# A two-block decoder with routed experts: gates and overflow list behind the 0/1 matrix, identity products on TensorE before it

**Profiler page.** How to read it: one execution, slowest core, us unless ns; L and a number is a source line. 1 busy time by engine, 2 the same in 40 slices (tenths; PEclk the granted TensorE clock), 3 DMA queues, 4 the chain that set the end, 5 groups by cost and what they waited for, 6 DMA issues and landing times. The chain is left out here.

```text
span 2937.6 us, 37772 instructions
## 1 busy us (share of the span) xinstructions
PE 2634.0 (90%) x15472; PEld 1431.2 (49%) x15472; DVE 777.9 (26%) x1711; ACT 541.1 (18%) x1278; POOL 486.3 (17%) x710
## 2 busy tenths in 40 slices
PE   8997899988769999999699999949999879999994
PEld 4654445445564444565455555524455445444441
DVE  2305111334321132240411111120346241211112
ACT  2105011322230111340100010021244210100100
POOL 2616110043300122360000000020235100000001
PEclk9997998998769999998799999979999789999997
DMA  5211003111001231020899999962010069999996
GB/s 182 74 58 43 29 32 116 40 39 43 32 2 37 86 110 58 23 88 0 307 411 411 411 411 411 411 249 69 1 59 31 28 235 409 411 411 411 411 411 248
DMA packets 180274, 532.34 MB, mean 181 GB/s; under 512 B 21361, under 2 KB 31473, under 8 KB 180145
## 3 DMA queue, kind: packets, MB, share of 16 engines
q1 hardware_dynamic: 167536, 505.22, 44.4%
q10 hardware_dynamic: 10240, 16.79, 1.6%
q0 software_dynamic: 2368, 8.52, 0.8%
HBM read 507.26 MB, written 23.10 MB: 181 GB/s over the span
## 5 line engine op out<-in xcount | busy, mean ns | idle before, releaser
L335 PE MATMUL psum<-weight_ring,hidden_T 128*128 128x512 f32 (+3 forms) x1664 | 657.7, 553 | 4.5 <-PEq L444 1.6
L335 PEld LDWEIGHTS psum<-weight_ring,hidden_T 128*128 128x128 f32 x1664 | 315.0, 196 | 319.2 <-issue 254.4
L2748 PE MATMUL psum<-hidden_T,arena 128*128 128x128 f32 x2304 | 288.8, 281 | 21.5 <-DVE hidden_T L2743 21.5
L2748 PEld LDWEIGHTS psum<-hidden_T,arena 128*128 128x128 f32 x2304 | 271.9, 195 | 70.8 <-issue 48.7
L2759 PE MATMUL psum<-arena,hidden_T 128*64 128x512 f32 x1344 | 295.7, 592 | 0.0
L2771 PE MATMUL psum<-weight_ring,hidden_T 128*64 128x512 f32 x1024 | 238.1, 607 | 39.4 <-DMA weight_ring<-in_moe_w_down 38.5
L2995 POOL DMA_INDIRECT arena<-expert_rows_out,arena x18 | 19.6, 1086 | 1085.8 <-issue 547.2
L2759 PEld LDWEIGHTS psum<-arena,hidden_T 128*64 128x64 f32 x1344 | 100.1, 137 | 188.3 <-issue 188.3
L2759 PE MATMUL psum<-weight_ring,hidden_T 128*64 128x512 f32 x704 | 155.0, 593 | 0.0
L2771 PEld LDWEIGHTS psum<-weight_ring,hidden_T 128*64 128x64 f32 x1024 | 71.6, 139 | 159.4 <-issue 137.6
L335 PE MATMUL psum<-weight_ring,arena 128*128 128x512 f32 (+2 forms) x320 | 123.3, 528 | 11.8 <-PEq L1072 10.8
(11 more groups left out here) (515 smaller groups left out, 2873.2 us busy)
## 6 DMA issues: line engine op xcount, KB each, us to landing
arena<-in_moe_w_up SPq DMA_DIRECT2D x84, 2048.0 KB, 24.1
weight_ring<-in_moe_w_down SPq DMA_DIRECT2D x64, 2048.0 KB, 24.0
weight_ring<-in_moe_w_up SPq DMA_DIRECT2D x44, 2048.0 KB, 23.3
expert_rows_out<-arena ACTq DMA_DIRECT2D x128, 128.0 KB, 5.5
weight_ring<-in_hg_w_in SPq DMA_DIRECT2D x8, 2048.0 KB, 10.1
weight_ring<-in_ev_w_in SPq DMA_DIRECT2D x8, 1536.0 KB, 7.0
weight_ring<-in_fox_w_in SPq DMA_DIRECT2D x6, 2048.0 KB, 8.0
weight_ring<-in_od_w_in SPq DMA_DIRECT2D x5, 2048.0 KB, 8.1
```

Of the source, the lines that this page charges most:

```text
L335: last = nc.tensor.matmul(out, l, r, start=i == 0, stop=i == len(left) - 1)
L2748: last = nc.tensor.matmul(g.psum[:, c // 4, (c % 4) * P:(c % 4 + 1) * P], keep[:, i, c * P:(c + 1) * P], row[:, i, :], start=i == 0, stop= ...
```

**Timings so far.**

| what | value |
|---|---|
| time, median of 3 (lowest to highest) | 2943.74 us (2935.26 to 2947.82) |
| profiled execution: its own time; span | 2939.39 us; 2937.6 us |
| busy over the span: PE, DVE, ACT, POOL | 90%, 26%, 18%, 17% |
| first expert layer: last product before the idle stretch ends; first pick; first `place` | 1414.50; 1433.74; 1441.33 |
| second expert layer: the same three | 2385.99; 2403.90; 2410.23 |
| TensorE's wait for `w_down`, from 1425 to 2250; from 2398 to the end | 6.1 us in 5 waits; 32.4 us in 21 waits |
| DMA in 1500 to 1550; in 1445 to 1454; in 2417 to 2420 | 410 GB/s; 0; 10 GB/s |

**Computes.**

```python
def hier_moe(h, w_grp, b_grp, w_rt, b_rt, w_up, w_down):
    xt = h.reshape(n_tok, dm)
    g_prob = jax.nn.softmax((xt @ w_grp).astype(jnp.float32) + b_grp.astype(jnp.float32), axis=-1)
    g_gate, g_idx = lax.top_k(g_prob, 1)
    e_logit = ((xt @ w_rt).astype(jnp.float32) + b_rt.astype(jnp.float32)).reshape(
        n_tok, N_GROUPS, EXPERTS_PER_GROUP)
    e_logit = jnp.take_along_axis(e_logit, g_idx[:, :, None], axis=1)[:, 0]
    e_val, e_idx = lax.top_k(e_logit, TOP_K)
    gate = jax.nn.softmax(e_val, axis=-1) * g_gate
    expert = (g_idx * EXPERTS_PER_GROUP + e_idx).reshape(-1)
...
    def expert_block(args):
        xb, e = args
        gate_up = xb @ w_up[e]
        a, u = jnp.split(gate_up, 2, axis=-1)
        return (jax.nn.silu(a) * u) @ w_down[e]
...
    y = y_pad.reshape(rows, dm)[dest] * w_sorted[:, None].astype(h.dtype)
    return jnp.zeros_like(xt).at[tok].add(y).reshape(bsz, length, dm)
```

**Modification.** The gates and the overflow list leave the end of `stage_route`; a function computes them, with the same operations, in `stage_experts`, on VectorE behind the second pair of matches. The clearing of the two result buffers is cut to one column and put behind the first 0/1 matrix. TensorE gets 18 more float32 products, identity (128x128) by 128x512, whose result in PSUM nothing reads: 8 before it waits for the assignments, 6 behind the counts, and 4 before it waits for the first 0/1 matrix. Two buffers move to other places in SBUF.

```diff
@@ -334,6 +334,12 @@
     for i, (l, r) in enumerate(zip(left, right)):
         last = nc.tensor.matmul(out, l, r, start=i == 0, stop=i == len(left) - 1)
     return last
+
+
+def keep_busy(nc, out, left, right, times):
+
+    for _ in range(times):
+        nc.tensor.matmul(out, left, right, start=True, stop=True)
 
 
 def rows_by_weights(g, pe, out, t, chunk, kchunks=KD, src=None):
@@ -2422,8 +2428,8 @@
     weights = ExpertWeights(g, layer)
     router = Router(g, layer)
     tiles = XT if layer else ALLT
-    stage_route(g, tiles, g.gain(4 + layer), keep, router, weights, gw, dest, slot, over)
-    stage_experts(g, layer, tiles, keep, slot, over, weights)
+    gates_and_overflow = stage_route(g, tiles, g.gain(4 + layer), keep, router, weights, gw, dest, slot, over)
+    stage_experts(g, layer, tiles, keep, slot, over, weights, gates_and_overflow)
     g.top = 5 * D + 64
     if layer:
         stage_combine_store(g, tiles, gw, dest)
@@ -2452,7 +2458,7 @@
     one = g.take(NEXP)
     gs, ge, goh = g.take(T, GROUPS), g.take(T, GROUPS), g.take(T, GROUPS)
     gm, gsum = g.take(T), g.take(T)
-    pick = g.take(T, NEXP)
+    pick = runs.rearrange("p e t -> p (e t)")[:, 0:T * NEXP].rearrange("p (t e) -> p t e", t=T)
     el, e2 = g.take(T, EPG), g.take(T, EPG)
     o1, o2 = g.take(T, EPG), g.take(T, EPG)
     m1, m2, ex, den, idx = (g.take(T) for _ in range(5))
@@ -2529,11 +2535,13 @@
             turn_back(0)
             turn_back(1)
 
+            keep_busy(nc, g.psum[:, 3, :], g.c("identity"), keep[:, 1, 0:512], 8)
             pe.wait_ge(*counted.at(1))
             nc.tensor.matmul(C_by_expert, g.c("before"), by_expert, start=True, stop=False)
             pe.wait_ge(*counted.at(2))
             nc.tensor.matmul(cnt, ones, runs[:, :, len(TILES) - 1], start=True, stop=True).then_inc(*counts_ready.up())
             nc.tensor.matmul(C_by_expert[:, :, 1:], ones, runs[:, :, 0:len(TILES) - 1], start=False, stop=True).then_inc(*counts_ready.up())
+            keep_busy(nc, g.psum[:, 3, :], g.c("identity"), keep[:, 1, 0:512], 6)
 
         @block.scalar
         def _(act):
@@ -2687,30 +2695,32 @@
             step()
             v.tensor_copy(dest[:, :, lo_t:], lo).then_inc(*placed.up())
             v.tensor_copy(slot[:, :, 0:T], lo).then_inc(*placed.up())
-
-            dve.wait_ge(*gate_exp.at(2))
-            v.tensor_reduce(gsum, ge, AX.X, ALU.add).then_inc(*chain.up())
-            step()
-            STT(den, ex, 1.0, gsum, ALU.add, ALU.mult).then_inc(*chain.up())
-            step()
-            v.reciprocal(gw[:, 0, lo_t:], den).then_inc(*chain.up())
-            step()
-            TT(gw[:, 1, lo_t:], gw[:, 0, lo_t:], ex, ALU.mult).then_inc(*chain.up())
-            bo = big.rearrange("p (j e) -> p j e", j=OVER)
-            TT(bo, inc.unsqueeze(1).to_broadcast([P, OVER, NEXP]), g.c("overs").unsqueeze(2).to_broadcast([P, OVER, NEXP]), ALU.is_le).then_inc(*chain.up())
-            step()
-            v.tensor_reduce(ovf[:, 0:OVER], bo, AX.X, ALU.add).then_inc(*chain.up())
-            step()
-            TS(ovf[:, 0:OVER], ovf[:, 0:OVER], float(NEXP - 1), None, ALU.min).then_inc(*chain.up())
-            v.tensor_copy(ovf[:, OVER:], inc[:, NEXP - 1:]).then_inc(*chain.up())
-            step()
-            v.tensor_copy(over, ovf).then_inc(*placed.up())
-            dve.wait_ge(*placed.at(3))
-    g.top = mark
-
-
-
-def stage_experts(g, layer, tiles, keep, slot, over, weights):
+            dve.wait_ge(*placed.at(2))
+
+    def gates_and_overflow(dve, late):
+
+        nc.vector.tensor_reduce(gsum, ge, AX.X, ALU.add).then_inc(*late.up())
+        dve.wait_ge(*late.last())
+        nc.vector.scalar_tensor_tensor(den, ex, 1.0, gsum, ALU.add, ALU.mult).then_inc(*late.up())
+        dve.wait_ge(*late.last())
+        nc.vector.reciprocal(gw[:, 0, lo_t:], den).then_inc(*late.up())
+        dve.wait_ge(*late.last())
+        nc.vector.tensor_tensor(gw[:, 1, lo_t:], gw[:, 0, lo_t:], ex, ALU.mult).then_inc(*late.up())
+        bo = big.rearrange("p (j e) -> p j e", j=OVER)
+        nc.vector.tensor_tensor(bo, inc.unsqueeze(1).to_broadcast([P, OVER, NEXP]), g.c("overs").unsqueeze(2).to_broadcast([P, OVER, NEXP]), ALU.is_le).then_inc(*late.up())
+        dve.wait_ge(*late.last())
+        nc.vector.tensor_reduce(ovf[:, 0:OVER], bo, AX.X, ALU.add).then_inc(*late.up())
+        dve.wait_ge(*late.last())
+        nc.vector.tensor_scalar(ovf[:, 0:OVER], ovf[:, 0:OVER], float(NEXP - 1), None, ALU.min).then_inc(*late.up())
+        nc.vector.tensor_copy(ovf[:, OVER:], inc[:, NEXP - 1:]).then_inc(*late.up())
+        dve.wait_ge(*late.last())
+        nc.vector.tensor_copy(over, ovf).then_inc(*late.up())
+        dve.wait_ge(*late.last())
+
+    return gates_and_overflow
+
+
+def stage_experts(g, layer, tiles, keep, slot, over, weights, gates_and_overflow):
 
 
     nc = g.nc
@@ -2728,7 +2738,8 @@
     xT = flat[:, 0:2 * 512].rearrange("p (a k r) -> p a k r", a=2, k=4)
     row, match0, match1 = (flat[:, 1024 + 640 * n:1024 + 640 * n + T * P].rearrange("p (t r) -> p t r", t=T) for n in range(3))
     s, act_, aT = flat[:, 2944:3200], flat[:, 3200:3456], flat[:, 3456:3712].rearrange("p (j r) -> p j r", j=2)
-    y = [g.take(512), g.take(512)]
+    y = [flat[:, 3712:4224], g.take(512)]
+    late = g.sig("vector_step")
     yr = g.a["y_rows"]
     numbers = g.c("slots").unsqueeze(1).to_broadcast([P, T, P])
     of = [slot[:, k, 0:T].unsqueeze(2).to_broadcast([P, T, P]) for k in range(2)]
@@ -2822,6 +2833,7 @@
                 pe.wait_ge(dn_in[n].sem, 16 * turn_down + (dn_in[n].base + 16))
                 tensor_down(n, n).then_inc(dn_ready.sem, 1)
 
+            keep_busy(nc, g.psum[:, 3, :], g.c("identity"), keep[:, 1, 0:512], 4)
             pe.wait_ge(onehot.sem, onehot.base + 1)
             for n in range(2):
                 pick(range(4 * n, 4 * n + 4)).then_inc(turned[n].sem, 1)
@@ -2847,9 +2859,6 @@
 
         @block.vector
         def _(dve):
-            for n in range(2):
-                nc.vector.memset(y[n], 0.0).then_inc(y_free[n].sem, 1)
-
             def matches(p):
                 for k, out in enumerate((match0, match1)):
                     match(k, out).then_inc(matched.sem, 1)
@@ -2860,7 +2869,10 @@
             join().then_inc(onehot.sem, 1)
             dve.wait_ge(onehot.sem, onehot.base + 1)
             dve.wait_ge(stepped.sem, stepped.base + 1)
+            for n in range(2):
+                nc.vector.memset(y[n][:, 0:1], 0.0).then_inc(y_free[n].sem, 1)
             matches(1)
+            gates_and_overflow(dve, late)
             for n in range(2):
                 dve.wait_ge(turned[n].sem, turned[n].base + 1)
                 place(n).then_inc(placed[n].sem, 1)
```

**Outcome.** The edit hardly moved the run time (-0.41%).

| what | before | after |
|---|---|---|
| time, median of 20 | 2935.68 us | 2926.28 us |
| ratio after to before (95% interval) | | 0.9959 (0.9945 to 0.9974) |
| profiled execution: time; span | 2939.39; 2937.6 us | 2934.87; 2932.9 us |
| first expert layer: turn-back to first pick; to first up product | 20.54; 32.49 us | 17.92; 26.95 us |
| second expert layer: the same | 18.99; 28.78 us | 18.91; 26.14 us |

The kernel became faster by 0.41%, 12.0 us of 2935.68, with an interval of 7.6 to 16.1 us. It is a small gain, but clear of noise. The medians differ by less, 9.40 us: the twenty times of the kernel before fall into two bunches, twelve from 2929.44 to 2935.70 us and eight from 2943.59 to 2950.94, and the median lies at the upper edge of the first.

A forecast was written before the change was run, and what follows sets the result against it. The prediction took VectorE's lone chain, then TensorE's own identity products, to bound the first picks, with TensorE or the weight stream limiting the expert loop; 5.1 plus 3.4 us gave 8.5, from 2943.7 to 2935.2 us, range 2926 to 2943.

The forecast's parts named there:

- the level that the sum started from: Whole kernel: the time before the change was taken as 2943.7 us, from which the gain of 8.5 us was subtracted.
- the start of the second layer's picks: Second expert layer: TensorE free at 2386.0, so picks start at 2403.3 rather than 2403.9 us.
- a microsecond gained before the first picks reaches the end: Both expert layers: time gained before the first picks reaches the end, whether TensorE or the weight stream limits the loop.
- to hide in VectorE's wait for the picks: First layer, VectorE: gates and overflow list return behind the second pair of matches, where it idles 5.85 us.
- the 18 products to hold the clock at 1.00: TensorE before the picks: identity products keep the clock at 1.00, not 0.50; 8, 6 and 4 take 7.0, 5.2, 3.5 us.
- way to slower: Both layers: clock falls, 18 products take 31 us against a wait of 19, picks some 15 us later, 2974 us; slower 0.06.
- TensorE's own products as the limit of the first picks: First layer: the identity products, counting and stage change set first picks at 1431.8, not 1433.74, 1.9 us earlier.
- First layer, forecast 5.1 us: First expert layer: picks start 1.9 us earlier and the first 20 take 3.2 us less, a gain of 5.1 us.
- Second layer, forecast 3.4 us: Second expert layer: picks start at 2403.3 rather than 2403.9 and the first 16 save 2.8 us, together 3.4 us.
- The verdict: Whole kernel: 0.29% gain, within half a per cent; chances 0.81 within 0.5%, 0.13 faster by over 0.5%, 0.06 slower.

**Why the kernel became faster, and where the prediction missed.**

Words used here: "picks" are the products that gather the rows of an expert pair, "turn-back" is the start of the product that turns the router's logits back, ahead of TensorE's idle stretch, and the stretches compared run from there to the first up product of the layer.

The main cause: in both expert layers the first up product comes earlier, by 5.54 us in the first and 2.64 us in the second, 8.18 us together. Most of it is the shorter chain on VectorE. With only the gates, the overflow list and the clearing moved, the two stretches shrank by 5.90 us, and the timed ratio was 0.9967 (0.9944 to 0.9990). With only the 18 identity products added they shrank by 1.21 us, at 0.9987 (0.9964 to 1.0010). The two together give 1.07 us more than their sum. The traces show what differs: ahead of the last burst of the first layer TensorE paused 2.41 us with the products alone, after which the clock fell, and 0.30 us in the changed kernel, where it did not. On top of the shorter chain the products gave 2.08 us in the first layer and 0.20 in the second; the timed runs are too coarse to show this share.

Two steps of the prediction failed. The larger is the level that the sum started from. It took 2943.7 us, a median of three executions, for the time of the kernel before; twenty gave 2935.68, 8.1 us lower, and that is most of the 8.9 us by which the forecast 2935.2 lies above the measured 2926.28. In the mechanism, the step that failed is the start of the second layer's picks. The prediction let the next stage begin 0.6 us after TensorE's last product and left out SyncE, which was still issuing a weight load: the picks came 0.08 us earlier, not 0.6.

Point by point:

- The prediction held that a microsecond gained before the first picks reaches the end. Right for the change itself: from the second layer's first up product to the end both kernels took 523.91 us, and in the first layer the next weight load was issued 34.26 us after the turn-back of the logits, not 39.80, the whole 5.54 us earlier. Of the gain from issuing SyncE's last load later, though, only 0.5 of 1.2 us reached the end.
- It expected the gates and the overflow list, moved behind the second pair of matches, to hide in VectorE's wait for the picks. Right: in the first layer they ended at 1435.81 us of the trace and VectorE still waited 1.43 us, in the second 1.23 us.
- It expected the 18 products to hold the clock at 1.00. Right in the changed kernel: 1.00 in every stretch of both layers from the turn-back to the first up product, and 16 records in 7.11 us against 7.0 forecast. Its way to slower, a clock that falls in spite of them, did not come: the longest pause between the bursts was 1.50 us. In the kernel with the products alone it came in part: TensorE paused 2.41 us, the clock went to 0.50, and four products took 5.37 us instead of 3.67. The price of that way, some 15 us in each layer, was set a little high for the first: its own terms (31.3 us of products, 1.0 of counting, 0.6 between stages) give 13.7 us there and 15.0 in the second.
- It named TensorE's own products as the limit of the first picks. Right: they began 1.0 us after the matrix was ready in the first layer, and with two products fewer in the last burst TensorE waited for the matrix instead, and the two stretches were 0.85 and 1.02 us shorter.
- First layer, forecast 5.1 us, measured 5.54: the picks started 2.62 us earlier (forecast 1.9) and ran 2.92 us faster (3.2). The start came sooner because counting took 0.7 us, not 1.0, and the change of stage 0.3 us of TensorE's time, not 0.6.
- Second layer, forecast 3.4 us, measured 2.64. The picks ran 2.56 us faster (forecast 2.8), and started 0.08 us earlier (0.6). SyncE's last weight issue ran until 2397.80 us of the trace, 1.1 us longer than TensorE's products, and everything went on 0.45 us after it. When this half of a matrix was issued in the next stage instead, that stage began 0.30 us after TensorE's last product, and this layer's stretch fell from 26.14 to 24.94 us.
- The level. The forecast difference of 8.5 us is near the 8.18 of the traces and the 9.40 of the medians, so it is the level that put the forecast time 8.9 us too high. The kernel before has times in two bunches, and two of the first three executions, 2943.74 and 2947.82 us, fell in the upper one.
- The verdict. The prediction called a gain of 0.29% "within half a per cent" and gave that case 0.81, as if little would be seen. The ratio shows 0.41%, 0.26 to 0.55%: a real gain. The forecast 8.5 us and the traced 8.2 us both lie in the timed interval of 7.6 to 16.1 us. Whether the 4 us between the traced gain and the 12.0 of the ratio are more than scatter stays open; the part ahead of the first expert layer, which no edit touches, moved by up to 17 us from trace to trace.

The traces also differ by +2.09 us between the layers. It is 1.34 us in the expert loop, whose last but one down product ran 0.7 us slower behind a wait of 4.06 us for its weights (4.07 in the kernel before), 0.82 in combining the results, and -0.07 in the layer behind. The loop took 492.69 us in the kernel before, 494.03 in the changed one, and 492.62 in the kernel with two products in its last burst, which starts the loop earlier still. So this does not look like something that the change gives back. Over the six traces the combining took 38.8 to 41.7 us and the layer behind 405.1 to 410.7, without an order that follows the edits.

**What to carry to other kernels.**

Move work that nobody needs yet behind the point where the next engine can start, and read from the timeline whether the moved operations end before that engine hands back. Filling TensorE's wait with dummy products is a small gain, here 2.28 us of traced time on top of the shorter chain, and easily lost: they should end no later than the data arrives (two products fewer gained another 1.87 us) and leave no long pause (one of 2.41 us lowered the clock). Where all engines meet at the end of a stage, write down when each arrives, the issuing engine of the loads included: once the longest chain is cut, the next one, here the DMA issue, sets the time.

**What the runs showed of the hardware beyond what was expected.**

- The clock fell while TensorE was working again. In the first layer of the kernel with the 18 products added and nothing moved, it stopped at 1429.59, restarted at 1432.00, had 1.00 until past 1433 and then 0.50 until past 1436, though it was busy from its restart on. Between the bursts of products, pauses of 1.50 and 1.73 us left it at 1.00; those of 2.41 and 2.96 us did not. The granted clock of short stretches was mostly 0.50 or 1.00, and values between, as the 0.59 of 1433 to 1434, stand between stretches of either level. The Trainium skill, "TensorE: Matmul & The Clock Gate", Part 1, has a table of two states, 1.2 and 2.4 GHz; the trace agrees, with 0.50 and 1.00.
- Issuing a load can take long. In the second layer of the changed kernel the issue of one half matrix (2 MB) held SyncE for 5.07 us, with 410 GB/s in flight, so the engine that only starts transfers became the last to reach the end of the stage. A busy DMA is not enough for this: two such issues took 0.95 us with no transfer under way, and 0.93 us in the expert loop with 422 GB/s under way.

```profile
1448.85 0.95 SPq L2388 DMA_DIRECT2D weight_ring<-in_moe_w_up  x2
...
1464.14 0.93 SPq L2388 DMA_DIRECT2D arena<-in_moe_w_up  x2
```

The long issues are those behind several loads issued back to back. By an estimate from these rows, 2 MB at 410 GB/s take 5.1 us, as long as the issue. That it waits until an earlier load has drained would fit, and no run here tests it.
